# Joining sliding attention with the output block, and turning the probabilities with a diagonal product

## The chip, the core and the metric

The kernel runs on one core of a Trainium2 chip. Its engines run side by side and wait for each other with semaphores: TensorE (PE, matrix products; PEld is its loading of weights), VectorE (DVE), ScalarE (ACT), GpSimd (POOL) and SyncE (SP), which here only issues DMA transfers. All times are microseconds (us) of the device for one launch.

## What is computed

Two layers of a hybrid decoder over 1024 prompt tokens and 8 sample tokens, d_model 1024. The parts that matter here, cut from the reference:

```python
def sink_attention(q, k, v, mask, sink):
    s = einsum('...qkgd,...skd->...kgqs', q, k) * (HEAD_DIM ** -0.5)
    s = where(mask, s, -inf)                     # window of 128 keys back
    m = maximum(max(s, axis=-1), sk)             # sk: a learned sink per head
    p = exp(s - m)
    p = p / (sum(p, axis=-1) + exp(sk - m))
    return einsum('...kgqs,...skd->...qkgd', p, v)

# in each layer
proj = h @ w_in                                  # q, k, v and the recurrence (HGRN2)
x += RMSNorm_post([attn ; rec] @ w_o)
x += RMSNorm_post(CrossAttn_4heads(RMSNorm_pre(x), memory K/V of 256 tokens))
x += RMSNorm_post(gated MLP with a causal convolution)
# memory K/V: RMSNorm(mem_prompt) @ w_xk and @ w_xv
```

Attention has 8 query heads of 64 and 2 key heads; the rest of w_o's input rows comes from the recurrence.

## The kernel before

**Layout and weights.** Activations lie transposed, features on the partitions, 1032 token columns beside each other. Every dense product is made of three f32r products (`mm3`, lines 257 to 259): high half times high, high times low, low times high. The low half of an activation is made by DVE after ACT made the high one. Weights come as slabs of 128x1024 f32 (512 KB) through a ring: SP loads a slab into one of two buffers `w_raw`, ACT makes `w_hi` (line 234), POOL makes `w_lo` (line 242), in 13 cases a layer DVE makes it (line 251). `w_hi` and `w_lo` have three slots. A table worked out at build time (`weight_plan`) says which visit of the weights uses which load, in which slot, and after which visit it is free. ACT calls `split_hi(fits_after(v))` at fixed places of its program: it splits all slabs whose slot is free once visit v-1 is done. Each engine's program is a fixed list, so ACT makes no split before what stands ahead of it.

**Window stage (`stage_window`).** 16 steps g: block b = g // 2 of 128 queries, four heads in each step. PE makes the scores of step g+3 (line 447), one memory group (one slab of w_xk or w_xv, 24 products of 256 columns, into bank 7), turns the probabilities of step g+1 by 8 transposes (line 457; 4 in the first two steps) and makes the values of step g (line 470). After groups 1, 3, 5 and 7, so before an even group, finished memory rows are turned too (line 494), and ACT copies them (line 557). DVE masks the scores and takes the maximum (`before`, lines 588 to 598), ACT makes the exponentials (line 526), DVE adds, inverts and multiplies all 1024 columns by the inverse (`after`, lines 603, 604, 606), PE turns, ACT copies the turned block (line 535), and after the values ACT and DVE split each finished output block of 128 columns (`out_high`, `out_low`, lines 550, 580). DVE also evacuates each memory group (line 611), and bank 7 is free for the next only then. `small`, `S`, `PT` and q, k, v lie in `xT`, `Y` and `win_small`.

**Output and query stage (`stage_output_query`).** A block of its own after the first; at its border every engine waits for all others. The 1032 columns are three chunks c of 384, 384 and 264. A unit is one slab k of w_o times one chunk: 24 products. The order is slabs 0 to 7 with chunks 0 and 1 each, then slabs 7 to 0 with chunk 2, so a slab is loaded again for the third chunk, but for the last three. ACT squares and copies each unit (lines 1478, 1481), DVE sums the squares. Between the units PE does the attention of the 8 sample rows, in four small pieces (scores, rows, probabilities, values), whose result chunk 2 needs (`so_lo`). After a mean over all slabs, DVE normalises (lines 1565, 1572), adds to x (line 1579), ACT makes its high half (line 1494) and DVE the low half (line 1589); then the 24 units of the query product w_xq run. x itself was spilled earlier, since the window stage uses its memory; SP brings it back with one transfer (line 1350) at the beginning of this stage.

## Time and profile before

| | us |
|---|---|
| median of 3 runs | 3635.97 (3630.38 to 3639.22) |
| profiled execution | 3634.12 |
| its span, first to last instruction | 3632.3 |
| window stage of layer 0 | 421.3 to 548.8 |
| output and query products of layer 0 | 556.2 to 769.5 |
| the same two in layer 1 | 2220.3 to 2347.7 and 2355.0 to 2568 |

The profile gives each engine's busy time, the granted clock of TensorE (1.00 is its upper level of 2.4 GHz, 0.50 its lower one of 1.2 GHz), and for each group of instructions the idle time of its engine just before it with what ended it. Instructions of one line and shape are merged in the timeline. An f32 product counts as two records, a transpose as one.

### The profile page before, as it was taken

The numbers are of one execution on the slowest core, as the hardware profiler recorded it, in microseconds if no ns is written. First come the engines' busy times: TensorE is split into PE (matmuls) and PEld (weight loads), VectorE is DVE, ScalarE is ACT, GpSimd is POOL, SyncE is SP. The second block draws the span as 40 slices with busy tenths as digits, with TensorE's granted clock in tenths as the row PEclk, the third lists the DMA queues.
The fourth block names the chain that finished last, engine by engine and source line by source line (L and its number), as shares of the span: only waits on it lengthen the run. The fifth ranks groups of instructions, "written<-read, shape, count | busy, mean of one in ns | idle before, by whom it ended". The sixth has DMA issues, their size and how long they took to land. (4 is left out here: it accounts for less than half of the span.)

```text
span 3632.3 us, 49879 instructions
## 1 busy us (share of the span) xinstructions
PE 3359.7 (92%) x20860; PEld 3139.7 (86%) x20860; DVE 2360.1 (65%) x3509; ACT 1193.9 (33%) x1849; POOL 677.1 (19%) x274
## 2 busy tenths in 40 slices
PE   6999789889999999999989997798899999999997
PEld 6999768778599999999879996698786999999996
DVE  6776781824276777767787777737334676776766
ACT  5342362424232222222344424533333322212222
POOL 1111132011132122121111111311122212122120
PEclk8999899999999999999999998999999999999998
DMA  4111223212421111111121122322033111111111
GB/s 163 42 42 63 69 82 117 76 47 76 174 68 47 42 53 44 44 47 42 56 75 40 48 65 67 105 105 70 30 130 143 56 41 53 41 47 47 41 53 54
DMA packets 67807, 245.74 MB, mean 68 GB/s; under 512 B 7936, under 2 KB 19456, under 8 KB 62208
## 3 DMA queue, kind: packets, MB, share of 16 engines
q1 hardware_dynamic: 67008, 242.32, 19.6%
q8 instruction: 165, 2.70, 0.3%
q14 instruction: 58, 0.48, 0.0%
q10 hardware_dynamic: 576, 0.24, 0.0%
HBM read 214.20 MB, written 23.04 MB: 65 GB/s over the span
## 5 line engine op out<-in xcount | busy, mean ns | idle before, releaser
L257 PE MATMUL ps<-hh,w_hi 128*128 128x344 f32 (+2 forms) x4320 | 1420.6, 329 | 112.2 <-issue 26.0
L259 PE MATMUL ps<-hh,w_lo 128*128 128x344 f32 (+2 forms) x4320 | 1392.8, 322 | 0.0
L258 PE MATMUL ps<-hl,w_hi 128*128 128x344 f32 (+2 forms) x4320 | 1392.4, 322 | 0.0
L242 POOL TENSOR_TENSOR w_lo<-w_raw,w_hi 128x1024 fp32r<-128x1024 f32 x270 | 676.9, 2509 | 2892.7 <-ACT w_hi L234 2892.7
L257 PEld LDWEIGHTS ps<-hh,w_hi 128*128 128x128 f32 x4320 | 823.8, 191 | 150.1 <-issue 94.0
L258 PEld LDWEIGHTS ps<-hl,w_hi 128*128 128x128 f32 x4320 | 823.9, 191 | 2.5 <-issue 0.2
L259 PEld LDWEIGHTS ps<-hh,w_lo 128*128 128x128 f32 x4320 | 823.1, 191 | 0.0
L2540 DVE TENSOR_TENSOR Y<-Y,ps 128x344 f32<-128x344 f32 x912 | 432.9, 513 | 156.1 <-PE ps L259 156.1
L234 ACT ACTIVATE w_hi<-w_raw 128x1024 fp32r<-128x1024 f32 x296 | 310.8, 1052 | 464.1 <-PE ps L259 397.0
L2336 ACT ACTIVATE f_c<-f_u,cT 128x1032 f32<-128x1032 f32 (+1 forms) x92 | 111.4, 1213 | 669.9 <-DVE f_u L2505 663.3
L259 PE MATMUL ps<-f_ghi,w_lo 128*128 128x344 f32 x960 | 307.8, 321 | 0.0
L257 PE MATMUL ps<-f_ghi,w_hi 128*128 128x344 f32 x960 | 306.2, 319 | 0.0
L258 PE MATMUL ps<-f_glo,w_hi 128*128 128x344 f32 x960 | 306.0, 319 | 0.0
L2513 DVE SCALAR_TENSOR_TENSOR f_c<-f_u,cT,f_c 128x1024 f32<-128x1024 f32 x172 | 225.2, 1309 | 98.8 <-ACT f_c L2336 95.8
L258 PEld LDWEIGHTS ps<-f_glo,w_hi 128*128 128x128 f32 x960 | 180.8, 188 | 0.0
L259 PEld LDWEIGHTS ps<-f_ghi,w_lo 128*128 128x128 f32 x960 | 180.2, 188 | 0.0
L257 PEld LDWEIGHTS ps<-f_ghi,w_hi 128*128 128x128 f32 x960 | 180.2, 188 | 0.0
L2505 DVE TENSOR_TENSOR f_u<-ps,rs 128x1032 f32<-128x1032 f32 x86 | 105.7, 1229 | 99.1 <-PE ps L259 98.8
L2515 DVE SCALAR_TENSOR_TENSOR f_c<-f_cache,cT,f_c 128x8 f32<-128x8 f32 x172 | 123.7, 719 | 6.2
L1553 DVE TENSOR_TENSOR oq_acc<-oq_acc,oq_sq 128x384 f32<-128x384 f32 (+1 forms) x84 | 43.3, 515 | 97.1 <-ACT oq_sq L1478 92.9
L1084 DVE TENSOR_TENSOR Y<-ps,rs 128x344 f32<-128x344 f32 x120 | 60.1, 509 | 53.5 <-PE ps L259 53.3
L2352 ACT ACTIVATE f_ghi<-f_c 128x1032 fp32r<-128x1032 f32 x42 | 44.9, 1068 | 149.3 <-DVE f_c L2521 149.3
(352 smaller groups left out, 3963.8 us busy)
## 6 DMA issues: line engine op xcount, KB each, us to landing
w_raw<-in_w_stream SPq DMA_DIRECT2D x296, 512.0 KB, 3.3
out_y_cols<-xT SPq DMA_DIRECT2D x9, 1376.0 KB, 6.3
xT<-out_y_cols SPq DMA_DIRECT2D x2, 4128.0 KB, 15.7
mem_keys<-in_cache_mem_k SPq DMA_DIRECT2D x8, 1024.0 KB, 4.8
mem_values<-in_cache_mem_k SPq DMA_DIRECT2D x8, 1024.0 KB, 5.0
mem_keys<-in_cache_mem_v SPq DMA_DIRECT2D x8, 1024.0 KB, 4.8
mem_values<-in_cache_mem_v SPq DMA_DIRECT2D x8, 1024.0 KB, 5.0
xT<-in_x_cols SPq DMA_DIRECT2D x1, 4128.0 KB, 14.9
```

What stands on the lines that cost most here:

```text
L234: nc.scalar.activation(w_hi[:, SLOT[m], :], w_raw[:, m % RR, :], ACT.Copy).then_inc(hi_done, 1)
L242: nc.gpsimd.tensor_tensor(w_lo[:, SLOT[m], :], w_raw[:, m % RR, :], w_hi[:, SLOT[m], :].bitcast(F32), ALU.subtract).then_inc(lo_done["pool ...
L257: nc.tensor.matmul(out, whi, mhi, start=start, stop=False)
L258: nc.tensor.matmul(out, whi, mlo, start=False, stop=False)
L259: return nc.tensor.matmul(out, wlo, mhi, start=False, stop=stop)
L1084: nc.vector.tensor_tensor(dst[:, cols(c)], ps[:, u % 3, 0:CH], rs[:, cols(c)], ALU.mult)\
L2336: nc.scalar.activation(C[:, h, at], U[:, h, 2 + at.start:2 + at.stop], ACT.Identity, bias=cT[:, l, 3, col:col + 1], scale=cT[:, l, 2, col: ...
L2352: nc.scalar.activation(gh[:, j % 2, :], C[:, 1, :], ACT.Copy).then_inc(f_gh, 1)
L2505: nc.vector.tensor_tensor(tokens3(U[:, h, 2:2 + T]), ps[:, 3 * h:3 * h + 3, 0:CH], tokens3(rs[:]), ALU.mult).then_inc(f_up, 1)
L2513: dve_c(nc.vector.scalar_tensor_tensor(c[:, 0:SEQ], U[:, h, t:t + SEQ], w, c[:, 0:SEQ], ALU.mult, ALU.add))
L2515: dve_c(nc.vector.scalar_tensor_tensor(c[:, SEQ:T], ca[:, col, t, :], w, c[:, SEQ:T], ALU.mult, ALU.add))
L2540: nc.vector.tensor_tensor(y, y, b, ALU.add).then_inc(f_y, 1)
```

## The change

The two stages become one block, `stage_window_output`. Steps 0 to 7 of the window now hold two memory groups each (2g+1 before the turn, 2g+2 behind it), so the memory is done after eight steps; steps 8 to 15 hold the first 11 units of w_o, in bank 7, one in each of steps 8 to 12 and two in each of 13 to 15. The units of w_o go by chunk: slabs 0 to 7 with chunk 0, 7 to 0 with chunk 1, 0 to 7 with chunk 2, so w_o is loaded 18 times a layer instead of 13. DVE no longer multiplies the probabilities; it builds a diagonal with the inverses (`DG`), and the turn is a plain product of the unnormalised probabilities with it. x comes back in three transfers, after the last values.

```diff
+    v += [(("wo", k, 2), S_WO + k) for k in range(KT)]
...
-                sp.dma_start(xT[:], io["y_cols"]).then_inc(x_in, 16)
...
+                load_slabs(sp, LOAD_OF[VISIT[l, "wo", 4, 1]] + 1)
+                sp.wait_ge(s["kv_out"], 32)
+                sp.wait_ge(s["pv"], n)
+                sp.wait_ge(dve_did, KEPT)
+                for c in range(NCH):
+                    sp.dma_start(xT[:, :, cols(c)], io["y_cols"][:, :, cols(c)]).then_inc(x_in[c], 16)
+                load_slabs(sp, fits_after(end) + RR)
...
     def turn(g):
-        last = nc.tensor.transpose(ps[:, 4 + half, P * h:P * h + P],
-                                   S[g % 3][:, 256 * h + P * half:256 * h + P * half + P], ident[:])
+        last = nc.tensor.matmul(ps[:, 4 + half, P * h:P * h + P],
+                                S[g % 3][:, 256 * h + P * half:256 * h + P * half + P],
+                                DG[g % 2][:, h, :], start=True, stop=True)
...
     # PE
+    memory(0)
+    turn(0)
     for g in range(n):
         if g + 3 < n:
             scores(g + 3)
-        if g in (2, 4, 6, 8):
-            turn_values(g // 2 - 1)
-        memory(g)
+        if 1 <= g <= 4:
+            turn_values(g - 1)
+        if g < KT:
+            memory(2 * g + 1)
+        else:
+            unit("wo", UNITS_OF[g][0])
         if g + 1 < n:
             turn(g + 1)
+        if g < KT - 1:
+            memory(2 * g + 2)
+        for u in UNITS_OF[g][1:]:
+            unit("wo", u)
         values(g)
+        if g == n - 2:
+            sample_scores()
+    mean(0)
+    unit("wo", 11)
+    sample_rows()
+    unit("wo", 12)
+    sample_probs()
+    unit("wo", 13)
+    unit("wo", 14)
+    sample_values()
+    unit("wo", 15)
+    unit("wo", 16)
...
     # ACT, in step g
         if g + 2 < n:
             exps(g + 2)
+        for u in UNITS_OF[g][:1]:
+            evacuate(u)
         if g + 1 < n:
             copy(g + 1)
-        split_hi(act, fits_after(VISIT[l, "mem", g]))
+        for u in UNITS_OF[g][1:]:
+            evacuate(u)
+        if g < KT:
+            split_hi(act, fits_after(VISIT[l, "mem", min(2 * g + 1, N_MEMW - 1)]))
+        else:
+            split_hi(act, fits_after(visit("wo", UNITS_OF[g][-1]) + 1))
...
     # DVE, after(g)
-        sv = view(S[g % 3], g)
-        nc.vector.tensor_tensor(sv, sv, over_cols(st[:, 5, :], 2 * P - keys_of(g)), ALU.mult)\
+        if g >= 2:
+            dve.wait_ge(s["turned"], g - 1)
+        nc.vector.tensor_tensor(DG[g % 2], over_heads(ident[:], 4), over_cols(st[:, 5, :], P), ALU.mult)\
...
+    UNITS_OF = [[]] * 8 + [[0], [1], [2], [3], [4], [5, 6], [7, 8], [9, 10]]
```

Three places as the programs' order shows them. First ACT in the middle of the window stage of layer 0, one step before the change (exponentials of four heads, copy of the turned block, a slab's high half, one row of the recurrence's output):

```order
L526 ACTIVATE xT,win_small<-xT,win_small 128x256 [waits w_negmax]
L526 ACTIVATE xT,win_small<-xT,win_small 128x256 [waits act_step] x3
L528 ACTIVATE win_small<-win_small 128x4 [waits act_step]
L535 ACTIVATE xT<-ps 128x1024 [waits w_pv,w_turned]
L234 ACTIVATE w_hi<-w_raw 128x1024 [waits w_used,raw_loaded1]
L569 ACTIVATE hh<-Y 128x1032
```

and the same place with the change (L1357 the exponentials, L1366 the copy, L235 the high halves):

```order
L1357 ACTIVATE xT,win_small<-xT,win_small 128x256 [waits w_negmax]
L1357 ACTIVATE xT,win_small<-xT,win_small 128x256 [waits act_step] x3
L1359 ACTIVATE win_small<-win_small 128x4 [waits act_step]
L1366 ACTIVATE xT<-ps 128x1024 [waits w_pv,w_turned]
L235 ACTIVATE w_hi<-w_raw 128x1024 [waits w_used,raw_loaded0]
L235 ACTIVATE w_hi<-w_raw 128x1024 [waits w_used,raw_loaded1]
L1376 ACTIVATE hh<-Y 128x384
```

Two slabs are split where one was, still behind the copy: in step g those of memory groups 2g+2 and 2g+3, in place of that of group g+2.

Second DVE in an early step before the change (evacuation of a memory group, `before`, `after`):

```order
L611 TENSOR_TENSOR mem_keys<-ps,mrs 128x256 [waits w_used]
L588 SCALAR_TENSOR_TENSOR xT<-ps,swa_mask 128x1024 [waits w_turned,w_scores]
L595 TENSOR_REDUCE win_small<-xT 128x4 [waits w_scores_used]
L596 TENSOR_TENSOR win_small<-win_small,sinks 128x4 [waits dve_step]
L597 TENSOR_TENSOR win_small<-sinks,win_small 128x4 [waits dve_step]
L598 TENSOR_SCALAR win_small<-win_small 128x4 [waits dve_step]
L603 TENSOR_TENSOR win_small<-win_small 128x4 [waits w_exp]
L604 RECIPROCAL win_small<-win_small 128x4 [waits dve_step]
L606 TENSOR_TENSOR xT<-xT,win_small 128x1024 [waits dve_step]
```

and with it (L1542 evacuates, L1518 to L1528 are `before`, L1533 to L1537 `after`):

```order
L1542 TENSOR_TENSOR mem_keys<-ps,mrs 128x256 [waits w_used]
L1518 SCALAR_TENSOR_TENSOR xT<-ps,swa_mask 128x1024 [waits w_turned,w_scores]
L1525 TENSOR_REDUCE win_small<-xT 128x4 [waits w_scores_used]
L1526 TENSOR_TENSOR win_small<-win_small,sinks 128x4 [waits dve_step]
L1527 TENSOR_TENSOR win_small<-sinks,win_small 128x4 [waits dve_step]
L1528 TENSOR_SCALAR win_small<-win_small 128x4 [waits dve_step]
L1542 TENSOR_TENSOR mem_keys<-ps,mrs 128x256 [waits w_used]
L1533 TENSOR_TENSOR win_small<-win_small 128x4 [waits w_exp]
L1534 RECIPROCAL win_small<-win_small 128x4 [waits dve_step]
L1537 TENSOR_TENSOR xT<-ident,win_small 128x512 [waits w_turned,dve_step]
```

A second evacuation stands between `before` and `after`, and the last instruction writes 512 columns of the diagonal instead of 1024 of probabilities.

Third SP in layer 0, from the storing of the memory keys on, before the change (`mem_k` out, the sample rows' window cache, x, slabs):

```order
L429 DMA out_mem_k<-mem_keys 128x2048 [waits w_m_out]
L416 UNCONDITIONAL_BRANCH [waits w_kv_out]
L1342 UNCONDITIONAL_BRANCH [waits barrier_Pool_Activation_PE_DVE_SP_release]
L1344 DMA ws_keys<-in_cache_win_k 128x1024
L1345 DMA ws_values<-in_cache_win_v 128x1024
L1346 DMA ws_sinks<-in_attn_sinks 64x1x1
L1350 DMA xT<-out_y_cols 128x8256 [waits ws_kept]
L225 DMA w_raw<-in_w_stream 128x1024 [waits lo_done] x5
```

and with it:

```order
L1134 DMA out_mem_k<-mem_keys 128x2048 [waits w_m_out]
L1136 DMA ws_keys<-in_cache_win_k 128x1024 [waits w_used]
L1137 DMA ws_values<-in_cache_win_v 128x1024
L1138 DMA ws_sinks<-in_attn_sinks 64x1x1
L226 DMA w_raw<-in_w_stream 128x1024 [waits lo_done] x8
L1145 DMA xT<-out_y_cols 128x8x384 [waits ws_vector,w_pv,w_kv_out]
L1145 DMA xT<-out_y_cols 128x8x384
L1145 DMA xT<-out_y_cols 128x8x264
L226 DMA w_raw<-in_w_stream 128x1024 [waits lo_done] x6
```

The barrier is gone; x stands behind the wait for the last values (`w_pv`), and of the slabs of w_o, those from (wo, 3, 1) on (unit 12) stand behind x.

## Rows read from the trace of the kernel before

**Rows 1.** The page: busy time of PE, its share, instructions

```profile
PE 3359.7 (92%) x20860; PEld 3139.7 (86%) x20860; DVE 2360.1 (65%) x3509; ACT 1193.9 (33%) x1849; POOL 677.1 (19%) x274
```

**Rows 2.** Stretches: length, busy time by engine, granted PE clock, DMA share, GB/s

```profile
421.30:548.80 127.50, 104.87 (x776) 83.39 (x776) 105.68 (x163) 85.02 (x200) 35.19 (x15) 0.93 0.22 72
548.80:556.20 7.40, 0.00 (x0) 0.00 (x0) 0.69 (x1) 1.65 (x2) 4.01 (x2) 0.66 0.51 149
...
630.30:657.90 27.60, 22.06 (x174) 21.11 (x172) 20.18 (x25) 17.75 (x33) 0.00 (x0) 0.98 0.24 77
657.90:716.10 58.20, 48.37 (x246) 45.35 (x246) 51.68 (x75) 24.69 (x46) 0.00 (x0) 0.92 0.24 82
```

**Rows 3.** Group of the turns, 421.3 to 548.8: busy, mean ns, idle before, releaser

```profile
L457 PE MATMUL ps<-ident,xT 128*128 128x128 f32 x120 | 17.3, 288 | 18.9 <-DVE xT L606 18.9
```

**Rows 4.** Timeline, PE: start, length, instruction, idle before it and releaser

```profile
433.72 0.66 PE L457 MATMUL ps<-ident,xT 128*128 128x128 f32 x2 [7.34 <-DVE xT L606]
556.25 0.66 PE L257 MATMUL ps<-hh,w_hi 128*128 128x384 f32 x1 [7.48 <-PEq L416]
```

**Rows 5.** Timeline, PE: eight f32 products, and eight transposes

```profile
160.89 1.95 PE L827 MATMUL ps<-xT 128*128 128x128 f32 x16
445.66 1.09 PE L457 MATMUL ps<-ident,xT 128*128 128x128 f32 x8
```

**Rows 6.** Timeline: `after` of step 1; end and evacuation of a memory group; `after` beside POOL

```profile
436.47 0.15 DVE L603 TENSOR_TENSOR win_small<-win_small 128x4 f32<-128x4 f32 x1
436.87 0.69 DVE L606 TENSOR_TENSOR xT<-xT,win_small 128x512 f32<-128x512 f32 x1
445.47 0.28 PE L259 MATMUL ps<-mem_hi,w_lo 128*128 128x256 f32 x1
445.79 0.42 DVE L611 TENSOR_TENSOR mem_keys<-ps,mrs 128x256 f32<-128x256 f32 x1 [0.19 <-PE ps L259]
486.83 3.09 DVE L606 TENSOR_TENSOR xT<-xT,win_small 128x1024 f32<-128x1024 f32 x1
```

**Rows 7.** Timeline: copy of the turned block, high and low split

```profile
491.11 1.02 ACT L535 ACTIVATE xT<-ps 128x1024 f32<-128x1024 f32 x1 [1.81 <-PE ps L457]
492.04 1.05 ACT L234 ACTIVATE w_hi<-w_raw 128x1024 fp32r<-128x1024 f32 x1
493.16 2.37 POOL L242 TENSOR_TENSOR w_lo<-w_raw,w_hi 128x1024 fp32r<-128x1024 f32 x1 [4.32 <-ACT w_hi L234]
```

**Rows 8.** Transfers, 505 to 580, 20 to 60, whole span: KB each, us to landing

```profile
xT<-out_y_cols SPq DMA_DIRECT2D x1, 4128.0 KB, 15.5
w_raw<-in_w_stream SPq DMA_DIRECT2D x3, 512.0 KB, 9.8
w_raw<-in_w_stream SPq DMA_DIRECT2D x296, 512.0 KB, 3.3
```

**Rows 9.** Stretches of 48, 48, 24, 24 products, columns as rows 2; PE's timeline

```profile
556.25:567.20 10.95, 10.95 (x50) 10.70 (x50) 0.36 (x2) 0.87 (x2) 0.00 (x0) 0.77 1.05 410
569.03:577.60 8.57, 8.57 (x51) 8.46 (x49) 0.79 (x2) 0.92 (x3) 2.38 (x1) 1.00 0.59 249
657.91:663.56 5.65, 5.65 (x24) 5.34 (x24) 3.89 (x7) 1.06 (x1) 0.00 (x0) 0.50 0.44 147
697.94:703.94 6.00, 6.00 (x24) 5.67 (x24) 5.96 (x14) 0.00 (x0) 0.00 (x0) 0.72 0.27 87
697.94 0.69 PE L257 MATMUL ps<-hh,w_hi 128*128 128x384 f32 x1 [3.47 <-DVE w_lo L251]
```

**Rows 10.** Groups by line, whole span, columns as rows 3

```profile
L251 DVE TENSOR_TENSOR w_lo<-w_raw,w_hi 128x1024 fp32r<-128x1024 f32 x26 | 31.7, 1220 | 0.6 <-ACT w_hi L234 0.4
...
L1579 DVE SCALAR_TENSOR_TENSOR xT<-Y,gT,xT 128x384 f32<-128x384 f32 (+1 forms) x48 | 24.2, 569 | 0.0
L1494 ACT ACTIVATE hh<-xT,gT 128x384 fp32r<-128x384 f32 (+1 forms) x48 | 23.3, 568 | 8.3 <-DVE xT L1579 8.3
...
L1572 DVE TENSOR_TENSOR Y<-Y,oq_rt 128x3072 f32<-128x3072 f32 (+1 forms) x6 | 18.1, 3023 | 0.1
```

827 lines of the change are left out of this document (413 added, 414 removed).

## Prediction

> **What bounds the kernel now.** I read the page's busy shares first: TensorE (PE) is busy for 92% of the span [rows 1], so a change pays by removing PE's waits and costs where it makes PE wait or work more. Next the busy time by stretch [rows 2], for layer 0 (layer 1 repeats it, so every sum is per layer and doubled at the end). PE is busy for 104.9 of the 127.5 us of the window stage, idle for the whole 7.4 us of the block's end, and leaves 15.4 us of the 85.8 us after 630.3 idle, where VectorE (DVE) is busy for most of the time. Then the groups of the window stage by line: of PE's waits, 18.9 us stand before the turns and end with the probabilities (L606) [rows 3]. Of the 18.9 us, 7.3 us are the one wait before the first turn [rows 4], which stays: the first memory product needs the low halves that end at about the same time. So 11.6 us of waits in the steps, 7.5 us at the block's end [rows 4] and part of the 15.4 us are what the joining can win.
>
> **The price of a turn.** A turn of four heads is now eight transposes, 1.09 us; the changed one is eight plain f32 products. The same form, 128x128 f32 with 16 records for 8 products, stands in the recurrence: 1.95 us [rows 5]. That is +0.86 us for 14 steps and half of it for the first two: **+12.9 us** a layer, all on PE. It can't be less than 0 and has no cover where PE is the last engine. The skill's page "TensorE: Matmul & The Clock Gate", section Terms, calls transpose mode 4 times faster for FP32; by that eight products would take 4.4 us and the term would be near +50 us; the trace shows 1.8 times, and the row goes into the sum.
>
> **What DVE saves.** The multiply over 1024 columns becomes one over 512, 1.23 us to 0.69 us (the 512 form: [rows 6]). I count nothing for it by itself: what matters is where it stands in the order.
>
> **Memory group, evacuation, diagonal.** In the new step PE runs an odd memory group and then the turn. DVE's order ahead of that turn is evacuation of this group, then two small instructions, then the diagonal. So PE waits after each odd group: 0.04 us to the evacuation, 0.42 us for it, 1.09 us from the first small instruction to the diagonal's end (436.47 to 437.56), 0.15 us to PE [rows 6]: 1.7 us, eight times, **+13.6 us**. The bounds are 0 (if the evacuation and DVE's rest came early, which the order forbids) and 3.5 us each, if the diagonal also met GpSimd (POOL): the same line took 3.09 us beside a POOL split instead of 1.23.
>
> **The even group's weights.** This is the largest term. ScalarE (ACT) splits the slabs of groups 2g+2 and 2g+3 at the end of its step g, behind the copy of turn g+1; before, each split served a group of the next step but one. PE wants group 2g+2 in the same step g, right after turn g+1. So from the end of the turn PE waits for copy, high split and POOL's low split: the copy begins as the turn ends, the high split 0.93 us behind it, POOL 1.12 us behind that for 2.37 us, and PE some 0.15 us later [rows 7], 4.6 us, in steps 1 to 6: **+27.6 us**. The third slab stands ready at the start and saves step 0; step 7 pays 2.4 us for the first output slab (the 4.6 less values and scores), and units 9 and 10 share bank 7 with no turn between, 1.0 us: **+3.4 us**. What could hide the 4.6 us is ACT reaching the split before the turn ends; its order puts the copy first, so only a shorter POOL split (2.37 us) would shrink it.
>
> **x behind the window.** SyncE now issues the three parts of x only when values(15) is done, and slab (wo, 3, 1), needed by unit 12, only behind them, while its buffer is long free. Let values(15) end at 0. DVE is ready with its copies at 1.1 us; the x transfer takes 15.5 us to land [rows 8], the slab's 512 KB behind it some 1.5 us more: 18.1. High split 1.05 us, low split 2.4 us, gaps 0.2 us: 21.8. ACT splits the next slab too, takes the last output block up at 20.7 and DVE finishes it at 22.1. PE has one mean, unit 11 and the sample rows to do, 5.1 us. So it waits **17.0 us**. For a slab in the queue behind x the rows have a case: behind the first spill, slabs took 9.8 us against 3.3 us for the usual one [rows 8]. The lower bound is a slab that shares the engines and lands soon after issue, some 3 us of wait; the upper 20 us. Before, the same transfer ran beside units 0 to 3.
>
> **Clock.** After the 3.47 us wait at 697.9 the 24 products took 6.00 us at a granted clock of 0.72, against 4.3 us at 1.00 (half of the 8.57 us of 48 products); after the wait of some 5.5 us that ends at 657.9 [rows 2], 24 products of 264 columns took 5.65 us at 0.50, against 264/384 of 4.3 us, 3.0 us, at full rate [rows 9]. So a wait costs 1.7 or 2.7 us more at the lower of the clock's two levels. The new waits of 4.6 us lie between: 2.1 us each, six times, and 2.4 us after the long one (the first 48 products after the block's end took 10.95 us against 8.57): **+15.0 us**. Bounds 0 and 30 us.
>
> **Later waits.** Units 11 to 23 and the query: from the sample rows' probabilities on, DVE has the normalising (2.3 + 3.0 us), the copies and one sum (1.2), the residual (8 x 0.57), must wait for ACT's high split (8 x 0.57) and makes its own low split (8 instructions of the residual's form) [rows 10]; the low half of the sample rows (0.5) stands behind that, and unit 16 needs it. That is 20.8 us; PE has units 13 to 15 and small products, 14.5 us, so it waits 6.3 us. Behind it DVE interleaves five low splits of slabs (1.2 us each [rows 10]) with c1's normalising and residual while PE's units last only 3.0 us: about 13 us of waits in five pieces. With 0.3 us at the sample probabilities and 4.6 us of clock 24.2 us, in place of 15.4 + 4.3 us now: **+4.5 us**, bounds -20 (all hidden, now that c0 and c1 are ready early) and +12. Ten more slab loads in all (five a layer, third pass over w_o) lie on POOL at 2.4 us beside units of 4.3 us: nothing, and at most one clock-free wait of 1 us if ACT is late.
>
> **What goes away:** 11.6 us in the steps, 7.5 us and 2.4 us of clock at the block's end: **-21.5 us**.
>
> Sum a layer: 12.9 + 13.6 + 27.6 + 3.4 + 17.0 + 15.0 + 4.5 - 21.5 = 72.5 us, both 145 us. The profiled execution took 3634.12 us (span 3632.3); with the sum 3779. The median of the runs shown is 1.85 us higher: **3781 us**.
>
> **Rivals.** (1) PE never waits for halves, because they are ready when a turn ends: the point is ACT's split done 3.6 us before PE arrives. Then 27.6, 3.4, 17.0 and 15.0 fall away and, with c0 and c1 ready early, the later waits too (-19.7 instead of +4.5): 12.9 + 13.6 - 19.7 - 21.5 = -14.7 a layer, 3607 us, **faster than before**. DVE's 1.2 us of slack a step speaks for it, ACT's order against: 4%. (2) The slab does not queue behind x: -17.0 - 2.4 a layer, 3742 us, 15%. The 9.8 us speak against, a queue order that no row shows for exactly these two transfers for. (3) The even groups' halves are there in time, but not the rest: -27.6 - 12.6, 3701 us, 8%. (4) The clock stays low through the stretches between the waits, since PE works only some 12 of every 18 us there: +20 us a layer, 3821 us, 12%; in the window stage of before it is at 0.93 with waits of 2 us [rows 2]. (5) The clock does not fall: products take the place of the transposes, and PE counts as busy: -15.0 a layer, 3751 us, 12%. The skill's page "TensorE: Matmul & The Clock Gate", section Part 4: PE-mode transpose, says that the full rate doesn't engage for transposes; that is the rule under which (5) would come; that low stretches stand behind long waits for plain products too [rows 9] speaks against it. (6) The change doesn't do what it says: the waits that it adds and removes cancel to within 0.3%: 2%.
>
> **The numbers.** The forecast has 47%; its own range is 3765 to 3800. The range that reaches down to (3) and up past (4) is 3700 to 3835. A measurement of this kernel tells about 0.3%, 11 us, from no change. Only (1) is faster and (6) the same: faster 0.04, same 0.02, slower 0.94.
>
> **What would show it.** Turns: 16 records, 1.95 us. PE's wait before the even memory group: 4 to 5 us, ended by POOL's low split, six times a layer, and 1.7 us before each early turn, ended by the diagonal on DVE. A wait of some 17 us before unit 12, ended by POOL, whose ACT instruction was waiting for a w_raw transfer. The first 16 memory groups and 8 window blocks should take about 140 us instead of the 127 us that all 16 blocks take. I am wrong if the even groups start within 1 us of their turn, or if the granted clock of the stretch is at 1.0 or under 0.75.

## The result and the profile after

The changed kernel took **3782.27 us** median (3780.99 to 3784.42, 4 runs); the kernel before, run beside it on the same chip, 3635.8 us (3630.38 to 3639.22). The ratio is 1.0405, 95% interval 1.0387 to 1.0423: slower by 4%. The forecast was 3781 us. The profiled execution of the changed kernel has a span of 3780.1 us, 147.8 us more than the profiled one of before.

The page's row of busy time, to be read against [rows 1]:

```profile
PE 3421.2 (91%) x21100; PEld 3200.0 (85%) x21100; DVE 2324.8 (62%) x3517; ACT 1208.6 (32%) x1871; POOL 698.1 (18%) x284
```

PE has only some 62 us more to do and stands idle for the rest of the added time; DVE has less to do than before. Where the time lies is shown by the busy time by stretch of layer 0, from the first memory group to the last query unit (columns as in [rows 2]):

```profile
436.76:580.30 143.54, 98.96 (x656) 86.16 (x657) 44.61 (x94) 49.47 (x113) 32.78 (x14) 0.87 0.20 69
580.30:660.10 79.80, 76.12 (x505) 67.39 (x505) 41.02 (x63) 43.70 (x99) 19.70 (x8) 1.00 0.16 50
660.10:688.04 27.94, 12.05 (x56) 11.14 (x56) 5.39 (x18) 9.13 (x15) 7.05 (x3) 0.69 0.66 226
688.04:709.08 21.04, 14.55 (x108) 13.93 (x108) 17.22 (x26) 7.78 (x17) 2.39 (x1) 0.93 0.15 51
709.08:779.50 70.42, 55.03 (x317) 52.44 (x318) 53.23 (x68) 32.04 (x57) 0.00 (x0) 0.88 0.25 79
779.50:850.30 70.80, 70.80 (x463) 70.43 (x461) 19.79 (x37) 15.30 (x25) 16.75 (x7) 1.00 0.21 71
```

The first row holds the 16 memory groups and eight window steps: PE idles for 44.6 of 143.5 us, and no other engine is busy for much over a third of it (DVE 44.6, ACT 49.5, POOL 32.8). That is the picture of engines that wait for one another in a ring, not of one that is full. The second row, the steps with output units, is nearly dense. The third is the wait for unit 12, the fourth and fifth are the stretch in which DVE is busiest.

From the start of v's turns to the start of the cross attention the changed kernel takes 429.4 us in layer 0 (425.45 to 854.85) and 430.3 in layer 1; the kernel before took 356.7 (421.36 to 778.06) and 356.1. That is +72.7 and +74.2 us; the rest of the program differs by +0.9 us in all. The forecast was +72.5 a layer.

Step 2 of layer 0 (copy of turn 3, splits and the even memory group; copy and splits are the instructions of [rows 7]):

```profile
480.69 1.02 ACT L1366 ACTIVATE xT<-ps 128x1024 f32<-128x1024 f32 x1 [3.48 <-PE ps L1174]
481.61 1.99 ACT L235 ACTIVATE w_hi<-w_raw 128x1024 fp32r<-128x1024 f32 x2
482.74 4.67 POOL L243 TENSOR_TENSOR w_lo<-w_raw,w_hi 128x1024 fp32r<-128x1024 f32 x2 [14.61 <-ACT w_hi L235]
485.13 0.58 PE L258 MATMUL ps<-mem_hi,w_hi 128*128 128x256 f32 x1 [4.48 <-POOL w_lo L243]
```

PE's turn ends at 480.7; then come, one behind the other, the copy, the high split, the low split and only then PE. POOL had been waiting for 14.61 us. The clock of that group, with the turn before it and the odd group behind it:

```profile
479.00:481.00 2.00, 1.66 (x15) 1.47 (x14) 0.02 (x1) 0.31 (x1) 0.00 (x0) 1.00 0.04 8
485.13:490.62 5.49, 5.49 (x26) 5.26 (x27) 0.00 (x0) 0.00 (x0) 2.28 (x1) 0.50 0.58 190
```

Ahead of the 4.48 us wait the granted clock is 1.00, behind it 0.50, the lower of its two levels (1.2 GHz), through the whole group, which takes 5.49 us instead of 3.12; at the next odd group it is 1.00 again.

The wait for unit 12 (SyncE's transfers, ACT's and POOL's splits, PE):

```profile
660.60 3.90 SPq L1145 DMA_DIRECT2D xT<-out_y_cols  x3
664.54 16.04 SPq L226 DMA_DIRECT2D w_raw<-in_w_stream  x3
676.74 1.06 ACT L235 ACTIVATE w_hi<-w_raw 128x1024 fp32r<-128x1024 f32 x1 [16.75 <-DMA w_raw<-in_w_stream]
678.94 0.58 ACT L1371 ACTIVATE hh<-ps 128x512 fp32r<-128x512 f32 x1
680.39 0.66 PE L258 MATMUL ps<-hh,w_hi 128*128 128x384 f32 x1 [14.99 <-DVE hl L1510]
```

ACT waits 16.75 us for a slab that was issued behind the three parts of x; the last window block's high half (L1371) stands behind that split in its order, DVE's low half behind that, and the first of POOL's two low splits ends at about the same time as DVE's instruction. So the profile names DVE; the cause is the transfer.

And a row that I had not looked for, the border to the cross attention, after and before:

```profile
854.85 0.77 PE L2049 MATMUL ps<-mem_keys,Y 128*128 128x256 f32 x1 [4.40 <-PEq L1120]
```

```profile
778.06 0.76 PE L2024 MATMUL ps<-mem_keys,Y 128*128 128x256 f32 x1 [8.55 <-PEq L1341]
```

4.15 us a layer are won there. Nothing in my sum says so.

### The profile page after: what moved, and what is told of

The parts are those of the page before. It is cut to its first block and busy times, and to the rows that moved or that the text cites. A ratio compares the mean times of both kernels' runs of the same rounds, so it can differ in the third digit from the quotient of the medians.

```text
span 3780.1 us, 50505 instructions
## 1 busy us (share of the span) xinstructions
PE 3421.2 (91%) x21100; PEld 3200.0 (85%) x21100; DVE 2324.8 (62%) x3517; ACT 1208.6 (32%) x1871; POOL 698.1 (18%) x284
## 3 DMA queue, kind: packets, MB, share of 16 engines
q1 hardware_dynamic: 74400, 247.56, 19.4%
## 5 line engine op out<-in xcount | busy, mean ns | idle before, releaser
L243 POOL TENSOR_TENSOR w_lo<-w_raw,w_hi 128x1024 fp32r<-128x1024 f32 x280 | 697.9, 2496 | 3019.5 <-ACT w_hi L235 3019.5
L235 ACT ACTIVATE w_hi<-w_raw 128x1024 fp32r<-128x1024 f32 x306 | 320.6, 1052 | 561.2 <-PE ps L260 428.3
L258 PE MATMUL ps<-mem_hi,w_hi 128*128 128x256 f32 x256 | 88.2, 345 | 71.6 <-POOL w_lo L243 53.8
L258 PEld LDWEIGHTS ps<-mem_hi,w_hi 128*128 128x128 f32 x256 | 61.0, 238 | 79.3 <-POOL w_lo L243 56.0
L1542 DVE TENSOR_TENSOR mem_keys<-ps,mrs 128x256 f32<-128x256 f32 x32 | 13.6, 425 | 184.9 <-PE ps L260 184.9
```

Of the source, the lines that this page charges most:

```text
L235: nc.scalar.activation(w_hi[:, SLOT[m], :], w_raw[:, m % RR, :], ACT.Copy).then_inc(hi_done, 1)
L243: nc.gpsimd.tensor_tensor(w_lo[:, SLOT[m], :], w_raw[:, m % RR, :], w_hi[:, SLOT[m], :].bitcast(F32), ALU.subtract).then_inc(lo_done["pool ...
L258: nc.tensor.matmul(out, whi, mhi, start=start, stop=False)
```

## The experiments

All times are medians; a ratio is against runs of the kernel before on the same chip. "Stage" is the time from v's first turn to the cross attention in layer 0: before 356.7 us, changed 429.4 us. The rest of the program, whose code is the same but for the place of some clears of semaphores, took between 2912.7 and 2924.1 us in the profiled executions (before 2919.5, changed 2920.4). So where two medians differ by less than some 10 us, the sum of the two stages of both layers is given beside them: before 712.8 us, changed 859.7 us.

### ACT splits the even group's slab before the copy

```diff
+                            if g < KT:
+                                split_hi(act, fits_after(VISIT[l, "mem", 2 * g]))
                             if g + 1 < n:
                                 copy(g + 1)
```

> The changed kernel with one thing moved: in steps 0 to 7 ScalarE (ACT) makes the high split of the next even group's slab (in step 7 that of the first output slab) ahead of the copy of turn g+1 instead of behind it. Theory (ACT's order makes PE wait): in the changed kernel ACT has finished the exps of a step about when PE ends the odd group, so the high split can be done 1.1 us later and POOL's low split 2.4 us after that, as the turn ends. The 4.5 us waits before the even groups (six a layer, 26.9 us in layer 0) fall to under 0.5 us, the 2.4 us before the first output unit too, and the groups behind them come back from 4.6 to 5.5 us to about 3.2 us (30.8 us to about 19 us in layer 0) if it is the wait that lowers the granted clock. Together 35 to 41 us a layer: 3700 to 3712 us. Rival A (the f32 products of the turn lower the clock, not the waits): the waits go but the groups stay at about 5.1 us, 29 us a layer, 3724 us. Rival B (POOL or the load is what is late, whoever splits first): the waits stay at over 3 us and the time at over 3760 us. Rival C (the copy behind the split is now late): the waits move before the values, 1 us for each of 8 steps, 3725 us with the groups at 3.2 us.

Measured: 3727.97 us, ratio 1.0257 (1.0242 to 1.0273); stage 402.3 us. The 4.5 us waits are gone in four of the six steps (0.15 to 0.96 us instead; in a fifth it is 0, but the turn ahead of it came 3.7 us late, and in the sixth 2.9 us are left), and the 16 memory groups take 52.4 us in all instead of 63.1 (before: 50.5). So it was ACT's order, and it was the waits that lowered the clock, since the products of the turns stayed. 27 us a layer came back, not 35 to 41. Three waits that are new or longer took part of it. The first:

```profile
483.77 2.34 POOL L243 TENSOR_TENSOR w_lo<-w_raw,w_hi 128x1024 fp32r<-128x1024 f32 x1 [6.04 <-ACT w_hi L235]
483.83 2.83 DVE L1539 TENSOR_TENSOR xT<-ident,win_small 128x512 f32<-128x512 f32 x1
486.71 0.58 PE L1174 MATMUL ps<-xT 128*128 128x128 f32 x1 [3.66 <-DVE xT L1539]
```

The diagonal that takes 0.69 us by itself [rows 6] took 2.83 us beside POOL's split, as the multiply of before took 3.09. The turn ran at the lower clock after it (3.55 us instead of 2.05). The Trainium skill, "GPSIMD Engine Reference", section 8 (Key points), says that GpSimd shares its SBUF interfaces with VectorE and contends with instructions that have two SBUF inputs; the diagonal has two, and the trace agrees. The second stands behind a slab that was in the queue behind the 1 MB store of the memory values:

```profile
502.61 1.06 ACT L235 ACTIVATE w_hi<-w_raw 128x1024 fp32r<-128x1024 f32 x1 [3.09 <-DMA w_raw<-in_w_stream]
506.14 0.39 PE L258 MATMUL ps<-mem_hi,w_hi 128*128 128x256 f32 x1 [2.94 <-POOL w_lo L243]
```

The third, 3.81 us before turn 8, ends with a diagonal that DVE made late, while ACT stood 4.74 us at a slab behind the cached tiles in SyncE's queue. In the changed kernel the steps were slow enough to hide all three.

### SyncE issues slabs before x

```diff
-                        load_slabs(sp, LOAD_OF[VISIT[l, "wo", 4, 1]] + 1)
+                        load_slabs(sp, LOAD_OF[VISIT[l, "wo", 2, 1]] + 1)
...
                             sp.dma_start(xT[:, :, cols(c)], io["y_cols"][:, :, cols(c)]).then_inc(x_in[c], 16)
+                            if c < 2:
+                                load_slabs(sp, LOAD_OF[VISIT[l, "wo", 0, 1]] + 1 + c)
```

> The changed kernel with the order of SyncE's queue alone changed: the slabs (wo, 3, 1) and (wo, 2, 1) are issued ahead of the three parts of x, two more behind the first part, one more behind the second. Theory (unit 12 waits only because its slab stands behind x in the queue, and ACT behind it): the 15.0 us wait before unit 12 falls to under 1 us and its group from 6.7 to 4.5 us; the sample rows' chain on VectorE (DVE) begins about 15 us earlier, so unit 16 starts about 14 to 15 us earlier too; a wait of 1 to 2 us may stand before unit 14, whose slab is behind the first part of x. 14 to 17 us a layer, 3748 to 3754 us. Rival A (the x transfer itself is what bounds: the residual waits for it): the wait before unit 12 goes and the wait before unit 16 grows from 6.5 us to about 20 us; no change, 3776 to 3785 us. Rival B (slab and x share the DMA engines whatever the order): the wait before unit 14 is 8 us or more, half of the gain, about 3767 us.

Measured: 3749.28 us, ratio 1.0323 (1.0307 to 1.0338); stage 414.6 us. The wait before unit 12 is gone, and unit 16 starts 34.4 us after the end of the last values instead of 49.0 us (652.7 to 687.11, against 660.1 to 709.08): 14.6 us, the expected amount. The waits behind it are not where I had put them: unit 14 doesn't wait, but 4.04 us stand before the sample rows' probabilities (0.91 in the changed kernel), and 4.45 us before unit 16.

```profile
662.23 1.06 ACT L235 ACTIVATE w_hi<-w_raw 128x1024 fp32r<-128x1024 f32 x1 [3.45 <-DMA w_raw<-in_w_stream]
666.56 0.28 PE L1282 MATMUL ps<-ident,ws_rows 64*128 64x64 f32 x1 [4.04 <-DVE ws_new L1665]
```

ACT waits for the slab behind the first part of x before it turns to the sample rows' exps, which are ready.

### Transposes again, the rest as changed

```diff
-                                    last = nc.tensor.matmul(ps[:, 4 + half, P * h:P * h + P],
...
-                                                            DG[g % 2][:, h, :], start=True, stop=True)
+                                    last = nc.tensor.transpose(ps[:, 4 + half, P * h:P * h + P],
+                                                               S[g % 3][:, 256 * h + P * half:256 * h + P * half + P], ident[:])
...
-                            nc.vector.tensor_tensor(DG[g % 2], over_heads(ident[:], 4), over_cols(st[:, 5, :], P), ALU.mult)\
+                            nc.vector.tensor_tensor(sv, sv, over_cols(st[:, 5, :], 2 * P - keys_of(g)), ALU.mult)\
```

> The changed kernel with one part undone: a turn is again transposes by the identity, and VectorE (DVE) multiplies the probabilities themselves (1024 columns, 1.23 us) instead of making a diagonal (512 columns, 0.69 us). The joining stays. Theory: turns fall from 2.0 to 1.09 us (13 us a layer), the wait before the eight early turns grows from 1.5 to 2.05 us (4 us), the even groups' waits stay at 4.5 us and their groups at 4.6 to 5.5 us, since it is the wait that lowers the clock: 9 us a layer, 3764 us, range 3755 to 3772. Rival A (transposes don't count as work for the clock and products do): the granted clock of the stretch from the first memory group to the first output unit falls below 0.87 and the even groups get slower by 0.5 us or more, so that less than half of the 18 us is left: 3773 us or more. Rival B (the wait before the even groups is POOL's and the DVE's longer instruction slows it): the multiply takes about 3 us beside POOL instead of 1.23: 3780 us or more.

Measured: 3770.55 us, ratio 1.0376 (1.0359 to 1.0393), 11.7 us less than the changed kernel where 18 were expected. The four runs lie between 3763 and 3776 us, so the total alone does not part the theory (3755 to 3772) from rival A (3773 or more); the sum of the stages is 848.9 us, 10.8 less. In layer 0 the turns take 17.2 us instead of 30.6 (-13.4), and PE's waits before them 20.2 instead of 14.2 (+6.0; expected +4): seven of the eight early ones are 2.06 us instead of 1.52, and the later ones together 4.2 us instead of 2.0. The waits before the even groups are the same to the hundredth, 4.47 to 4.49 us. The six groups behind them take 29.0 us in sum, 30.8 in the changed kernel: with transposes in the place of the products these groups were not slower. The granted clock over the whole stretch did fall, from 0.87 to 0.81 (139.0 us, first row below), so half of rival A's sign is there. A part of its cost is there too, behind a shorter wait: the first output unit, which waits 2.40 us in both kernels, takes 4.47 us at a granted clock of 1.00 with products (second row) and 5.84 us at 0.74 with transposes (third row), and the same in layer 1.

```profile
429.91:568.94 139.03, 90.70 (x592) 77.78 (x592) 48.32 (x94) 49.46 (x113) 32.78 (x14) 0.81 0.21 70
```

```profile
580.30:584.77 4.47, 4.47 (x24) 4.15 (x24) 1.61 (x2) 3.12 (x8) 2.05 (x1) 1.00 0.49 166
```

```profile
568.94:574.78 5.84, 5.83 (x24) 5.52 (x24) 2.46 (x4) 3.98 (x11) 2.40 (x1) 0.74 0.44 157
```

The second and fifth experiments, which keep the product turns, have 4.47 and 4.48 us there in both layers. The turn ahead of that unit is also shorter with transposes, and the wait before it longer (2.06 against 1.52 us), so the runs don't part the kind of the work from its amount.

### The diagonal alone, in the kernel before

The opposite edit, with the same two statements, in the window stage of the kernel before (`DG` in the same unused row of `xT`).

> The kernel before with the diagonal alone: turns as f32 products with a diagonal of the inverse sums, nothing joined. Theory: each turn takes 0.9 us more (13 us a layer), and DVE's 0.54 us a step less shorten the 11.6 us of waits for the probabilities; at most 16 x 0.54 = 8.6 us of it comes back. 4 to 13 us a layer: 3644 to 3662 us, most likely 3650. Rival (the steps are bound by DVE, so the longer turns fill PE's idle time): the window stage gets 0 to 8 us shorter a layer: 3620 to 3636 us.

Measured: 3633.81 us, ratio 1.0001 (0.9991 to 1.0011): **no change**, where I had put 3650 (the stages' sum is 714.8 us, 1.9 us more than before). The turns do take 13.4 us more in layer 0 (30.7 instead of 17.3), but the waits before them shrink from 18.9 to 9.2 us, and small pieces in the rest of the stage give another 3. The views of the line that turns, before and with the diagonal (idle of PE and of its weight loads together, both layers):

```profile
L457 PE MATMUL ps<-ident,xT x240: 271/273/447, 433.7 to 2342.4; 128*128 128x128 f32 x120
  DVE xT L606: 65.2, 46
```

```profile
L458 PE MATMUL ps<-xT x480: 270/275/553, 430.5 to 2339.9; 128*128 128x128 f32 x160
  DVE xT L609: 26.3, 14
```

That is 9.7 us in 16 steps, a little more than the 0.54 us each that DVE's instruction is shorter. It also no longer meets POOL's split: all 32 diagonals there took 0.69 us, while the multiplies of before took 1.22 us in the median and up to 3.11:

```profile
L606 DVE TENSOR_TENSOR xT<-xT,win_small x32: 691/1225/3106, 432.9 to 2340.3; 128x1024 f32<-128x1024 f32 x28, 128x512 f32<-128x512 f32 x4
```

```profile
L609 DVE TENSOR_TENSOR xT<-ident,win_small x32: 691/692/694, 429.7 to 2337.3; 128x512 f32<-128x512 f32 x32
```

So the price of the diagonal is not a number of its own: 0 where DVE was what PE waited for, 12 us for both layers where PE waited for something else.

### DVE makes the diagonal before the odd group's evacuation

```diff
+                            if g + 1 < n:
+                                after(g + 1)
                             if g < KT:
                                 memory(2 * g + 1)
-                            if g + 1 < n:
-                                after(g + 1)
```

> The changed kernel with VectorE's (DVE's) order alone changed in steps 0 to 7: the diagonal of turn g+1 is made ahead of the evacuation of the odd memory group instead of behind it. Theory (PE waits 1.5 us before each early turn only because of that order): the eight waits of 1.52 us before the turns fall to under 0.2 us, and the 4.5 us before the even groups stay, since they are counted from the end of the turn (copy, high split, low split): 12 us a layer, 3754 to 3762 us. Rival A (ACT's exps end too late for an earlier copy, so the wait moves behind the turn): the waits before the even groups grow to about 6 us and the time stays within 5 us of 3782. Rival B (the even groups now wait for the bank that is evacuated late): 0.5 us of each 1.5 comes back, 3766 us.

Measured: 3759.02 us, ratio 1.0345 (1.0330 to 1.0360), 23 us less; stage 419.7 us. The eight waits are gone, the even groups' stay at 4.48 to 4.49 us (one 4.83). The theory holds; a later wait of 1.4 us before turn 9 grew to 3.2.

### Three orders together, then transposes, then the mean

The first of these has ACT's split at the head of the step, ahead of the exps, DVE's diagonal behind the even group's evacuation, slabs ahead of x as in the second experiment, and one slab each between the stores of the memory keys and values and the cached tiles:

```diff
                                 out_high(g // 2 - 1)
+                            if g < KT:
+                                split_hi(act, fits_after(VISIT[l, "mem", 2 * g]))
                             if g + 2 < n:
                                 exps(g + 2)
...
                             if g < KT:
                                 memory(2 * g)
+                            if g < KT and g + 1 < n:
+                                after(g + 1)
                             if g + 2 < n:
                                 before(g + 2)
...
-                        load_slabs(sp, LOAD_OF[VISIT[l, "mem", KT + 2]])
+                        load_slabs(sp, LOAD_OF[VISIT[l, "wo", 3, 0]] + 1)
                         sp.wait_ge(s["t_out"], 4)
                         sp.dma_start(io["mem_v"][l], mv).then_inc(mem_stored, 16)
```

The second undoes the diagonal on top of it, with the edit of the third experiment. The third moves the first mean on top of that:

```diff
                             if g == n - 2:
                                 sample_scores()
-                        mean(0)
+                                mean(0)
...
+                            if g == n - 2:
+                                root(0)
...
+                            if g == n - 2:
+                                normalise(0)
```

> The changed kernel with the orders of three engines mended, nothing else: ACT makes the even group's high split at the head of steps 0 to 7, ahead of the exps; DVE makes the diagonal right behind the even group's evacuation, ahead of the next step's mask and maximum; SyncE issues slabs ahead of x (as in the second experiment) and of the stores of the memory keys and values, the stores and the two cached window tiles one at a time between slabs. Theory: the gains of the single parts add: 27 us a layer as measured for the split, 14.5 as measured for the slabs, 12 for the diagonal, and some 8 us that the split alone left, since two waits of 2.9 and 3.8 us there stood behind a store of 1 MB or the cached tiles in SyncE's queue, and one of 3.7 us behind a diagonal of 2.83 us beside POOL: 61 us a layer, 3660 us, range 3648 to 3675. Rival (DVE and POOL slow each other wherever the split goes: in this order POOL's split falls on the mask and the maximum, and exps, copies and turns come late): waits of 1 to 2 us before most turns or groups, 3685 us or more.

> The kernel of e6_orders with the diagonal undone as well: transposes by the identity and the multiply over all probabilities on DVE. Theory (with PE's waits gone, PE is the last engine in the early steps and DVE has time, so the turn's price counts in full): 0.95 us for 14 turns and 0.5 for two, 14 us a layer less: about 28 us under e6_orders, 3632 us if that takes 3660. Rival (DVE's longer instruction, 1.23 for 0.69 us and more beside POOL, makes PE wait again, as in the kernel before): less than half of it, 3646 us or more.

> The kernel of e7_orders_transposes with one thing moved: the mean, the root and the normalising of the first 384 columns stand in step 14 and 15 of the window instead of behind it, since all their output units are done by then; only the residual still waits for x. Theory (DVE's chain from the sample rows to unit 16 is what PE waits for, 4.0 us before the sample probabilities and 4.5 us before unit 16 in the second experiment, and normalising takes 6.2 us of it): 5 to 7 us a layer, 10 to 14 us under e7_orders_transposes; 3620 us, faster than the kernel before by 0.3% or more. Rival (DVE has no such time in step 15, so its part of the window comes late, or x_0 is the new last): no change within 5 us.

Measured: **3641.73 us**, ratio 1.0028 (1.0018 to 1.0039), for the three orders with products; 3652.17 us, 1.0050 (1.0038 to 1.0062), with transposes; 3644.50 us, 1.0029 (1.0016 to 1.0042), with transposes and the early mean.

The orders give 140.5 us, against the 122 that I had added up, which is outside the range that I had given (3648 to 3675): in layer 0 the stage is 361.2 us. The even groups' waits are 0 to 0.4 us, the turns' 0.9 us in all.

With transposes the median is 10 us higher where I expected it 28 us lower. That is the rival: the turns are 13 us a layer shorter, and waits behind DVE's long instruction give all of it back. That they cost 10 us more than they save is not shown: the sum of the stages is 724.1 us with products and 726.6 with transposes, and 8 of the 10.5 us between the two spans lie in the rest of the program.

```profile
L1543 DVE TENSOR_TENSOR xT<-ident,win_small x32: 691/693/2806, 433.2 to 2379.7; 128x512 f32<-128x512 f32 x32
  PE ps L1178: 1.8, 4
```

```profile
L1541 DVE TENSOR_TENSOR xT<-xT,win_small x32: 691/1224/3224, 436.8 to 2390.2; 128x1024 f32<-128x1024 f32 x28, 128x512 f32<-128x512 f32 x4
  PE ps L1178: 13.9, 8
```

PE's waits for this line alone grow from 1.8 to 13.9 us; others stand before memory groups (2.0, 1.6 and 2.2 us at 463.9, 485.9 and 507.8), and one of 3.7 us before turn 9. So the diagonal, which cost 12 us in the changed kernel and nothing in the kernel before, costs nothing here either; by the stages it wins 2.5 us, by the medians 10.

The early mean gives 7.7 us (4.9 in the stages) where 10 to 14 were expected, and the kernel is not faster than the one before, as I had expected. The wait before unit 16 fell from 4.5 to 0.1 us, but the one before the sample probabilities grew to 5.9, again from ACT's order: its exps stand behind a split that waits for a slab.

```profile
613.74 1.06 ACT L235 ACTIVATE w_hi<-w_raw 128x1024 fp32r<-128x1024 f32 x1 [5.29 <-DMA w_raw<-in_w_stream]
618.07 0.36 PE L1283 MATMUL ps<-ident,ws_rows 64*128 64x64 f32 x1 [5.87 <-DVE ws_new L1672]
```

### Exps of the sample rows first, and the orders behind them

```diff
                         evacuate(11)
-                        split_hi(act, fits_after(visit("wo", 11) + 1))
                         act.wait_ge(dve_did, NEG)
...
                         nc.scalar.activation(stt[:, 4:5], stt[:, 2:3], ACT.Exp).then_inc(act_did, 1)
+                        split_hi(act, fits_after(visit("wo", 11) + 1))
```

> The kernel of e6_orders (products with the diagonal) with the early mean of e8_early_mean, and with ACT's two exps of the sample rows ahead of its next high split instead of behind it. Theory: in e6_orders PE waits 4.0 us before the sample probabilities because ACT, in its order, first waits for a slab that lands behind the first part of x, and in e8_early_mean that wait was 5.9 us and ate part of the gain; with the exps ahead it falls to under 1 us, the residual starts 4 to 6 us earlier, and the wait before unit 16 stays under 2 us: 8 to 9 us a layer under e6_orders, 3624 us (3618 to 3630). Rival (the first part of x, not ACT's order, is the last thing then): the residual waits for x, the wait moves to unit 14 or 16, and the time is 3634 us or more.

Measured: 3635.15 us, ratio 0.9999 (0.9990 to 1.0007): 6.6 us under the three orders (10.8 in the stages, which come to 713.3), where 17 were expected. The wait before the probabilities is gone, and 5.3 us now stand before unit 16, as the rival said, though not for its reason. Its row names the sample rows' low half on DVE:

```profile
627.85 0.56 PE L258 MATMUL ps<-hh,w_hi 128*128 128x264 f32 x1 [5.31 <-DVE hl L1689]
```

That instruction stands in DVE's order behind half of x's low halves, which wait for all of ACT's high ones. x itself was not late: DVE was busy with a sum until it began the residual at 612.4, and waited for no transfer there; but the residual's eight instructions took 6.5 us, beside POOL's splits, instead of 4.3.

Next, three more orders (PE's shown; DVE's second low half stands inside `normalise(1)`, and `evacuate(21)` ahead of the squares of x):

```diff
-                            if g + 3 < n:
-                                scores(g + 3)
                             if 1 <= g <= 4:
                                 turn_values(g - 1)
+                            if g + 3 < n:
+                                scores(g + 3)
```

> The kernel of e9_mean_exps with three more orders changed: PE turns the memory values ahead of the scores, so that ACT's copy of them is hidden; DVE makes the low half of the second slab of the third pass between the reciprocal and the multiply of the second normalising and the next one ahead of the residual; and unit 21's square and slab stand ahead of the squares of x. Theory: four waits of 0.78 us a layer before the odd groups go (3 us), and of the 13 us of waits before units 20 to 23 and the first query unit 3 to 5 us: 6 to 8 us a layer, 3610 us (3606 to 3616). Rival (DVE has no idle time between unit 16 and the first query unit, so that an order can't help there): only the 3 us a layer, 3618 us.

Measured: 3630.25 us, ratio 0.9989 (0.9979 to 0.9998): 4.9 us less where 12 to 16 over both layers were expected. Of the four waits of 0.8 us one went, two became 0.2 and one 1.5. The waits before units 20 to 23 were 5.5 us in four pieces and are 6.7 us in two (5.51 before unit 22): they moved. The rival's cause holds: between unit 16 and the first query unit, 626 to 666, DVE is idle for 2.8 us in four pieces.

Last, finer steps (`high(c)` in ACT in two halves of four rows, each behind its half of the residual), and the sample rows' low half ahead of x's:

```diff
-                        high(0)
+                        high(0, (0,))
                         evacuate(14)
...
+                        high(0, (1,))
...
+                        dve.wait_ge(act_did, OUT_HIGH)
+                        nc.vector.tensor_tensor(hl[:, 0:G, SEQ:T], heads(so[:]), hh[:, 0:G, SEQ:T].bitcast(F32), ALU.subtract)\
+                            .then_inc(dve_did, 1)
+                        low(0, range(4))
+                        low(0, range(4, KT))
```

> The kernel of e10_late_orders with the end of the output block cut finer: ACT makes the high halves of x in two halves of four rows, the first while DVE still works at the residual's second four rows, and the sample rows' low half, which unit 16 needs, stands ahead of x's low halves on DVE instead of between them. Theory (the 4.9 us wait before unit 16 is only DVE's order plus the 3.6 us in which DVE waits for all eight of ACT's high halves): the wait before unit 16 falls to under 1 us, its group to 3.2 us, and of the 11 us before units 20 to 23 and the first query unit 2 to 4 us go: 6 to 9 us a layer, 3612 to 3618 us, under the kernel before with its clear moved (3624). Rival (DVE's work, not its order, is the limit of this stretch): the wait moves from unit 16 to the later units, only the 3.6 us are won, 3623 us.

Measured: **3620.96 us**, ratio 0.9966 (0.9954 to 0.9978); stage 350.2 us, the shortest. The wait before unit 16 is gone, but 2.04 us stand before the mean that follows it; the wait before unit 22 (5.51 us there) is 5.60, and of the 11.2 us before units 20 to 23 and the first query unit nothing went: they are 12.2. Between theory (3612 to 3618) and rival (3623).

### The border, in the kernel before

```diff
                             .then_inc(kv_in, 16)
+                        clear(sp, "hg", "w")
                         load_slabs(sp, LOAD_OF[VISIT[l, "wo", 4, 0]] + 1)
...
                         sp.wait_ge(mem_stored, 32 * (l + 1))
-                        clear(sp, "hg", "w")
```

> The kernel before with one line moved: SyncE clears the semaphores of the mixer and the window (42 and 22) at the head of the output stage instead of at its end. In the changed kernel the wait before the cross attention is 4.41 us instead of 8.56; its mixer's semaphores are cleared at the head of the joined stage and the window's after the next border. Theory (SyncE's 64 clears, not the joining, stand between the last slab's load and the border): the wait falls to 4.4 us, 4.15 us a layer, 3626 us (ratio 0.9977). Rival (the border's length comes from something else, as the code that is loaded or what else changed with the joining): the wait stays at 8.6 us and the time at 3634.

Measured: 3624.34 us, ratio 0.9974 (0.9965 to 0.9983). The wait is 4.41 us, that of the changed kernel within 0.01 us. SyncE's last slab and PE's first product behind it, first in the kernel before, then here:

```profile
773.10 0.33 SPq L225 DMA_DIRECT2D w_raw<-in_w_stream  x1
778.06 0.76 PE L2024 MATMUL ps<-mem_keys,Y 128*128 128x256 f32 x1 [8.55 <-PEq L1341]
```

```profile
769.33 0.33 SPq L225 DMA_DIRECT2D w_raw<-in_w_stream  x1
770.12 1.28 ACT L2216 ACT_TABLE_LOAD   x1 [3.22 <-PEq L1341]
770.15 1.19 PE L2024 MATMUL ps<-mem_keys,Y 128*128 128x256 f32 x2 [4.41 <-PEq L1341]
```

From the slab to the product it is 4.96 us there and 0.82 here: SyncE, which in these kernels also clears semaphores and not only issues transfers, stood at its clears. The stage's two lists of names hold 44 and 22, so they are 66, not the 64 that I had counted. One line moved, nothing joined, gives 9 to 11 us by the medians and 8.0 in the stages, of which the two waits are 8.3. So the 4.15 us a layer that the changed kernel wins at the border have nothing to do with what is computed.

## Why the prediction was right, and where it was not

The total is right to 1.3 us, and that close it is by luck: terms that were left out or too small, 8.9 us a layer in all, stand against 8.8 us of terms that were too large or had the border's saving left out. The mechanism is right in its main terms, each of which an experiment took away. Here the terms, per layer, predicted and measured in layer 0 (from the groups of PE's timeline).

- **Price of a turn:** +12.9, measured +13.3 (30.6 against 17.3 us). Eight products take 2.05 us in most turns, 1.95 in the rest. This is PE's part only; as the run with transposes shows, taking the products out of the changed kernel gives back 6 us a layer, because DVE's longer multiply takes the other half. I counted the saving on DVE at nothing "by itself", which was only half right: in this kernel's order it covers 6 of the 13 us a layer.
- **Memory group, evacuation, diagonal:** 1.7 us each, measured 1.52, eight times: 12.2 instead of 13.6. The order was the cause, as the fifth experiment shows.
- **Even group's weights:** 27.6, measured 26.9 (4.48 us six times against 4.6), and the cause, copy before split, is shown by the first experiment. Behind it the first output slab 2.40 (2.4) and units 9 to 10 1.05 (1.0). Not in the sum: 1.35 us before turn 9 and 0.6 us twice.
- **x behind the window:** 17.0, measured 15.0. The queue did what I assumed: the slab landed 12 us after its issue, behind x. SyncE issued x 0.5 us after the last values instead of 1.1, and ACT had the slab 16.6 us after them instead of 18.1.
- **Clock:** 15.0, measured 12.2 for the six groups and 2.3 for unit 12. The step from rows of either level, 1.7 and 2.7 us, held. Rival (4) falls: behind the 4.5 us waits the clock was 0.50 to 0.63 over the group and back at 1.00 by the next odd one. So does rival (5): the clock fell with products in the turns. The page that would have had (5) come, "TensorE: Matmul & The Clock Gate" of the Trainium skill, section Part 4: PE-mode transpose, says that the full rate doesn't engage for transposes. The groups behind the 4.5 us waits show no cost of that (30.8 us with product turns, 29.0 with transposes); the first output unit behind its 2.40 us wait agrees with it, 4.47 us with products and 5.84 with transposes.
- **Later waits:** +4.5 (24.2 in place of 19.7), measured +10.3: 29.7 in place of 19.4. **This step was mis-sized by 5.8 us.** The 29.7 are 22.8 us of waits (0.91 before the sample probabilities against 0.3, 6.49 before unit 16 against 6.3, then 15.4 in seven pieces against 13 in five) and 6.9 us of clock against 4.6. The five pieces that I had listed, before units 20 to 23 and the first query unit, come to 10.0 us; there DVE is the limit, with 2.8 us of idle time between 709 and 750. I had left out the two behind them, 2.05 us before a mean and 3.32 before the fifth query unit. The first is the pattern of the first experiment once more: ACT's root stands behind a split that waits for a slab.

```profile
760.26 1.06 ACT L235 ACTIVATE w_hi<-w_raw 128x1024 fp32r<-128x1024 f32 x1 [4.07 <-DMA w_raw<-in_w_stream]
761.22 0.56 ACT L1407 ACTIVATE oq_rt<-ps,epst 128x384 f32<-128x384 f32 x1
761.93 0.68 PE L1255 MATMUL ps<-oq_acc,ones 128*128 128x264 f32 x2 [2.05 <-ACT oq_rt L1407]
```

  x is not what these slabs wait behind, since it had landed by 678. ACT waits 19.9 us for slabs in this stretch and 20.8 with the slabs ahead of x (second experiment), and PE's waits from unit 20 on were the same to 0.1 us. No run moved this root, and in layer 0 the waits from unit 20 to the fifth query unit came to 15.4 to 17.6 us in every joined kernel.
- **What goes away:** 21.5, borne out: the steps' waits for probabilities were replaced, and no border is left inside the stage.
- **Missing from the sum:** the border to the cross attention, -4.15 us. The line that clears semaphores was in the diff; I read it as bookkeeping. SyncE's 66 clears stood at the end of the output stage, behind the last slab, where every engine waits for them. This and most of the later waits' excess cancel.

With these the measured sum is 13.3 + 12.2 + 26.9 + 3.5 + 2.5 + 15.0 + 14.5 + 10.3 - 21.4 - 4.2 = 72.6, against +72.7 by the spans; smaller pieces of both signs cancel (the first memory group is 0.5 us slower, the first wait 1.1 us shorter).

Rival (1), the joining without its waits, was given 3607 us. The experiments came to 3642 with the orders alone and to 3621 with seven more changes, the latter 0.34% under the kernel before. But 9 to 11 us of that are the semaphores, which the kernel before can have too: against it with its clear moved, 3624, the best joined form is level (ratios 0.9966 and 0.9974, whose intervals overlap; the stages come to 700.2 and 704.8 us). Whether the joining itself gains anything measurable is therefore not shown; the two were not run on the same chip. The changed kernel's loss, 147 us, is the loss of three orders: the same program with the orders mended lies 8 us over the kernel before.

## What to carry to other kernels

When two stages are joined, write down for each engine what stands ahead of the instruction that another engine waits for: here one split behind a copy, one diagonal behind an evacuation and two slabs behind x cost 140 us, and no engine was full meanwhile. The price of an instruction depends on who is last: the same diagonal cost 12 us in one order, nothing in a second, and won 2.5 us (by the medians 10) in a third, so a price taken from one order must not be carried to another. Read the housekeeping lines too, such as semaphores that are cleared at the end of a stage.

## What the runs showed of the hardware

- 66 semaphores cleared by SyncE at a stage's end take 4.14 us (PE's wait is 8.55 against 4.41 us), 63 ns each.
- A DVE instruction of 0.69 us took 2.8 us beside a POOL split, one of 1.22 us up to 3.2 us; POOL's own took its usual 2.34 us, and DVE's ended 0.5 us behind it.
- After waits of 4.5 us the next 24 products took 4.6 to 5.5 us instead of 3.1 in the changed kernel, at a granted clock of 0.50 in three of six groups and 0.56 to 0.63 in the others; behind waits of 1.52 us the 16 records of a turn took no more than 2.06 us. Behind a wait of 2.40 us the clock stayed at 1.00 where the turns are products, and was 0.74 where they are transposes.
- A slab of 512 KB, 3.4 us by the page's median, landed 12 us after its issue behind 4 MB of x.
